# Expert weights of a mixture-of-experts encoder block: cast to bf16 while loading from f32, instead of copied to bf16 in DRAM first

## The chip, the cores and the metric

One Trainium2 chip, eight NeuronCores. Every core runs the same program on two of the sixteen sequences and reads its own copy of all weights. The metric is the device time of the slowest core in microseconds. An engine of a core runs its own stream of instructions in order: TensorE (PE), VectorE (DVE), ScalarE (ACT), GpSimd (POOL) and SyncE (SP). Transfers are issued here from SyncE's queue and from GpSimd's queue. GpSimd's can cast between types, add to their destination and take row numbers from a tile (gather, scatter). Both queues are worked by the core's 16 DMA engines.

## What is computed

```python
h = rms_norm(x, norm1_g)
z = h @ w_in                       # 1024 -> 512 | 512 | 512 | 1024 | 1024
gates = sigmoid(z[..., 1536:] + b_gate)
y_conv = conformer_conv(z[..., :512], z[..., 512:1024], ...)   # 31 taps, LayerNorm, silu, 512 -> 1024
y_pool = multiscale_pool(z[..., 1024:1536], ...)
x = x + (gates[..., :1024] * y_conv + gates[..., 1024:] * y_pool) @ w_out

h = rms_norm(x, norm2_g)
aff = softmax(h @ w_router)                     # 16 experts
top_val, top_idx = top_k(aff per expert, 256)   # per sequence of 2048 tokens
xg  = h[top_idx]
hid = silu(xg @ w_gate[e]) * (xg @ w_up[e])     # 1024 -> 1024
ye  = (hid @ w_down[e]) * top_val
x   = x + scatter_add(ye, top_idx)

x = x + sigmoid(rms_norm(x, norm3_g) @ w_pg + b_pg) * rms_norm(p @ w_ple)
out = rms_norm(x, final_g)
```

The three expert matrices are 1024 x 1024 f32 for each of 16 experts, 48 matrices of 4 MiB.

## The kernel before

All products are in bf16 with f32 accumulation. The program is a chain of segments with a barrier behind each (all engines wait until everything issued so far is done).

For each of the two sequences there are three passes over four blocks of 512 tokens. Pass A (tileA L468, transA, pairA, uA, pool_block) loads tiles of x, normalizes and transposes them and multiplies by the first 1536 columns of w_in; its weights are loaded into the tile WA by load_w (L420) from GpSimd, f32 rows cast to bf16. Pass B (convB L581, lnB) does the depthwise convolution as 31 diagonal matrices on TensorE, and the layer norm; at its start WA is loaded again, with the other 2048 columns of w_in, which pass C needs. Pass C (gateC L635, tileC L683) computes the gates for a block and then, for its four tiles of 128 tokens, the product with W_out (L671), the new residual x1 (L675), the second norm h2 and the softmax of the router. Each tile stores x1 (L696) and h2 (L700) to DRAM from SyncE's queue; the tiles x1t and h2t have two buffers each, so the next tile but one waits for these stores. The last blocks of a pass have no gates behind them.

Then comes top-k over both sequences (topk_round L836), nearly all of it on VectorE, then the expert stage. For an expert, gather (L869) fetches the 512 chosen rows of h2 with four indirect transfers from GpSimd, trgE (L882) transposes them, hidE (L907) does gate and up products (ffn1, L903), Silu on ScalarE (L914) and the product on VectorE (L915) for eight columns of 128, downE (L918) the down products (L928) for four quarters q of 128 rows, each evicted by ScalarE (L933) and VectorE (L936) into ye, which has two buffers, and scatterE (L939) adds a quarter to ACC in DRAM from GpSimd. Two scatters to the same sequence wait for each other. The weights lie in WE with two slots, one per expert in turn. At the end of the expert stage GpSimd loads Wpg and Wple for the last stage, which adds ACC to x1 and computes the gated embedding and the final norm.

Before the change the expert weights take two steps. convert_weights (L459) issues from GpSimd, spread over passes A to C of both sequences, 48 times two transfers from f32 in DRAM to bf16 in DRAM (W16). load_expert (L809) later loads these bf16 matrices into WE from SyncE's queue, 24 transfers of 256 KB an expert. The entries PERSIST and BACKGROUND let the copies run past the barriers.

The order of the instructions on each engine is found by a small list scheduler when the program is built (_schedule_seg, L145): at each step it takes, of the next 48 instructions of each engine, the one that can start first by its own cost model, and among DMA issues of an engine keeps the order in which they were written. The load for expert e+2 is written behind the scatters of expert e (L960).

Of the kernel before, what the change touches and what calls it, by code (L numbers as in the profile page):

```python
# [7 lines left out]
BF16 = mybir.dt.bfloat16  # L8
# [7 lines left out]
D = 1024  # L16
NSEQ = 2
TOK = NSEQ * S
NE = 16
# [51 lines left out]
class Prog:  # L71
# [2 lines left out]
    LAT = 0.2  # L74
    TBL = 1.3
    cur_cls = None
    PERSIST = ('w16',)
    BACKGROUND = ('cv',)

    def __init__(self, nc, stack):  # L80
        self.nc = nc
# [59 lines left out]
    def barrier(self):  # L141
        self.segs.append([])
        self.res = {k: v for k, v in self.res.items() if isinstance(k, tuple) and k[0] in self.PERSIST}

# [60 lines left out]
    def finalize(self):  # L205
# [20 lines left out]
        for si, order in enumerate(orders):  # L226
            for e in self.ENG:
                for o in order[e]:
                    waits = []
                    need = {}  # L230
                    for d in o.deps:
                        s_, v_ = self.ops[d].rec
                        if s_.startswith(self.BACKGROUND):
                            v_ = final[s_]
# [22 lines left out]
            last = si == len(orders) - 1  # L257
            snap = {s_: v_ for s_, v_ in snaps[si].items() if last or not s_.startswith(self.BACKGROUND)}
            for e in self.ENG:
# [26 lines left out]
def build(debug=False, stop_after=None):  # L286
# [3 lines left out]
    def dram(name, shape, dt, kind):  # L290
        return nc.dram_tensor(name, list(shape), dt, kind=kind).ap()
# [18 lines left out]
    out = dram("out", [TOK, D], F32, "ExternalOutput")  # L310
    X1 = dram("x1_scr", [TOK, D], F32, "Internal")
    H2 = dram("h2_scr", [TOK, D], BF16, "Internal")
    ACC = dram("acc_scr", [TOK, D], F32, "Internal")
    W16 = [dram("w16_%d" % m, [NE, D, D], BF16, "Internal") for m in range(3)]

    ARENA = 206 * K
    NXT = 3
# [12 lines left out]
    P = Prog(nc, stack)  # L330
# [17 lines left out]
    def dump(name, ap, reads, eng='sp'):  # L348
        if not debug:
# [9 lines left out]
         writes=['wr'], dma='su_wr')  # L359
# [60 lines left out]
    def load_w(dst, src, key, nk, eng='pool'):  # L420
        def emit(e):
            return [e.dma_start(out=dst[:, k, :], in_=src[k * 128:(k + 1) * 128, :]) for k in range(nk)]
        P.op(eng, emit, writes=[key], dma='w_' + key if isinstance(key, str) else 'w_' + "_".join(map(str, key)), ndma=nk)
# [3 lines left out]
         writes=['Wpool'], dma='w_Wpool', ndma=4)  # L427
# [25 lines left out]
    cntC = [0]  # L453
    hbmap = {}
    W32 = (w_eg, w_eu, w_ed)
    conv_list = [(e_, m) for e_ in range(NE) for m in range(3)]
    conv_pos = [0]

    def convert_weights(n, dep=None):  # L459
        for _ in range(n):  # L460
            if conv_pos[0] >= len(conv_list):
                return
            e_, m = conv_list[conv_pos[0]]
            conv_pos[0] += 1
            P.op('pool', lambda e, e_=e_, m=m: [e.dma_start(out=W16[m][e_, hh * 512:(hh + 1) * 512, :], in_=W32[m][e_, hh * 512:(hh + 1) * 512, :], max_dma_last_dim=2048) for hh in range(2)],  # L465
                 after=([dep] if dep is not None else []), writes=[('w16', e_, m)], dma='cv%d' % (conv_pos[0] % 4), ndma=2)

    def tileA(s, b, tl):  # L468
        r0 = s * S
        i = 4 * b + tl  # L470
        slot = cntA[0] % NXT
        hs = cntA[0] % NHB
        cntA[0] += 1
        hbmap[(s, b, tl)] = hs
        xt = XT[slot]
        src = x[r0 + i * 128: r0 + (i + 1) * 128, :]
        P.op('sp', lambda e: e.dma_start(out=xt[:], in_=src), writes=[('xtA', slot)], dma='xtA%d' % slot)
        c = rms_rstd(xt[:], hb[:, hs, :], [('xtA', slot)], [('hb', hs)])
        P.op('dve', lambda e: e.scalar_tensor_tensor(
            out=hb[:, hs, :], in0=xt[:], scalar=st[:, c:c + 1], in1=g1b[:], op0=ALU.mult, op1=ALU.mult),  # L480
            reads=[('xtA', slot), ('st', c), 'g1b'], writes=[('hb', hs)])

    def transA(s, b, jp):
        bk = P.bank()
        hss = [hbmap[(s, b, tl)] for tl in range(4)]

        def tr(e):
            r = None
            for jj in range(2):
                for tl in range(4):  # L490
                    r = e.transpose(out=psb(bk)[:, (jj * 4 + tl) * 128:(jj * 4 + tl + 1) * 128],
                                    in_=hb[:, hss[tl], (2 * jp + jj) * 128:(2 * jp + jj + 1) * 128], identity=ident_bf[:])
            return r
        P.op('pe', tr, reads=[('hb', t_) for t_ in hss] + ['ident_bf'], writes=[('ps', bk)])
        src = psb(bk).rearrange("p (j t) -> p j t", j=2)
        dst = hT[:, 2 * jp:2 * jp + 2, b * 512:(b + 1) * 512]
        if jp % 2 == 0:
            P.op('act', lambda e: e.activation(out=dst, in_=src, func=AF.Copy), reads=[('ps', bk)], writes=[('hT', b, jp)])
        else:
            P.op('dve', lambda e: e.tensor_copy(out=dst, in_=src), reads=[('ps', bk)], writes=[('hT', b, jp)])  # L500
# [19 lines left out]
    def uA(b, i):  # L520
        hTr = [('hT', b, jp) for jp in range(4)]
        bu = P.bank()
        P.op('pe', mm_hT(bu, WA, 1024 + i * 128, b), reads=hTr + ['WA'], writes=[('ps', bu)])
        dst = upad[:, i, 8 + b * 512: 8 + (b + 1) * 512]
        if i % 2 == 0:
            P.op('act', lambda e: e.activation(out=dst, in_=psf(bu), func=AF.Copy), reads=[('ps', bu)], writes=[('u', b, i)])
        else:
            P.op('dve', lambda e: e.tensor_copy(out=dst, in_=psf(bu)), reads=[('ps', bu)], writes=[('u', b, i)])  # L528
# [46 lines left out]
    def zpadA(i):  # L575
        P.op('dve', lambda e: e.memset(vpad[:, i, 0:15], 0.0), writes=[('vz', i, 0)])
        P.op('dve', lambda e: e.memset(vpad[:, i, 15 + S:VW], 0.0), writes=[('vz', i, 1)])
        P.op('dve', lambda e: e.memset(upad[:, i, 0:8], 0.0), writes=[('uz', i, 0)])
        P.op('dve', lambda e: e.memset(upad[:, i, 8 + S:UW], 0.0), writes=[('uz', i, 1)])
# [155 lines left out]
    for s in range(NSEQ):  # L735
        load_w(WA[:, :, 0:1536], w_in[:, 0:1536], 'WA', 8)
        for i in range(4):
            zpadA(i)
        for b in range(4):
            for tl in range(4):  # L740
                tileA(s, b, tl)
            for jp in range(4):
                transA(s, b, jp)
            for i in range(4):
                pairA(b, i)
            for i in range(4):
                uA(b, i)
            convert_weights(2, ('u', b, 3))
            if b >= 1:
                pool_block(b - 1)  # L750
        pool_block(3)
        if s == 0:
            dump("hT", hT[:], [('hT', b, jp) for b in range(4) for jp in range(4)])
            dump("vpad", vpad[:], [('v', b, i) for b in range(4) for i in range(4)])
            dump("upad", upad[:], [('u', b, i) for b in range(4) for i in range(4)])
            dump("dd", dd[:], [('d', b, i) for b in range(4) for i in range(4)])
        P.barrier()
        if stop_after == 'A':
            stopped = True
            break  # L760
        load_w(WA, w_in[:, 1536:3584], 'WA', 8)
        if s == 1:
            zero_acc()
        for b in range(4):
            for i in range(4):
                convB(b, i)
            convert_weights(2, ('cb', 3))
            lnB(b)
        if s == 0:
            dump("c_act", c_act[:], [('ca', b, i) for b in range(4) for i in range(4)])  # L770
        P.barrier()
        if stop_after == 'B':
            stopped = True
            break
        for i in range(3):
            loadC(s, i)
        for b in range(4):
            for j in range(8):
                gateC(b, j)
            convert_weights(2, ('mg', b % 2, 7))  # L780
            if s == 0 and b == 0:
                dump("mg", mgs[0][:], [('mg', 0, j) for j in range(8)])
            for tl in range(4):
                tileC(s, b, tl)
        P.barrier()
        if stop_after == 'C':
            stopped = True
            break
# [5 lines left out]
    WE = [[em.take("we%d_%d" % (sl, m), [128, 8, D], BF16) for m in range(3)] for sl in range(2)]  # L794
# [14 lines left out]
    def load_expert(e_):  # L809
        sl = e_ % 2  # L810
        for m in range(3):
            for k2 in range(2):
                def emit(e, m=m, k2=k2):
                    return [e.dma_start(out=WE[sl][m][:, k, :], in_=W16[m][e_, k * 128:(k + 1) * 128, :]) for k in range(4 * k2, 4 * k2 + 4)]
                P.op('sp', emit, reads=[('w16', e_, m)], writes=[('we', sl, m, k) for k in range(4 * k2, 4 * k2 + 4)],
                     dma='we%d_%d_%d' % (sl, m, k2), ndma=4)

    load_expert(0)
    load_expert(1)

    def affT_blk(i4):
# [27 lines left out]
    def trix(bk, src):  # L849
        def emit(e):  # L850
# [9 lines left out]
         reads=['idxf'], writes=['idxf'])  # L860
    P.op('dve', lambda e: e.tensor_copy(out=idxT[:], in_=idxf[:]), reads=['idxf'], writes=['idxT'])  # L861
    P.op('act', lambda e: e.activation(out=tvT[:], in_=psf(bv)[:, 0:64].rearrange("p (h c) -> p h c", h=2), func=AF.Copy),
         reads=[('ps', bv)], writes=['tvT'])
# [84 lines left out]
    for e_ in range(NE):  # L948
        sl = e_ % 2
# [216 lines left out]
```

How the kernel before makes its waits and increments, by code:

```python
                    def run(eh, waits=waits, o=o, sem=sem):  # L245
                        for s_, v_ in waits:
                            eh.wait_ge(sems[s_], v_)
                        r = o.emit(eh)
                        if isinstance(r, (list, tuple)):
                            assert o.dma is not None and len(r) == o.ndma
                            for x in r:
                                x.then_inc(sem, 16)
                        else:
                            assert o.dma is None or o.ndma == 1
                            r.then_inc(sem, 16 if o.dma is not None else 1)
# [8 lines left out]
                def runb(eh, waits=waits):  # L264
                    for s_, v_ in waits:
                        eh.wait_ge(sems[s_], v_)
```

## Time and profile before

| what | us |
|---|---|
| median of 3 runs (2805.97 to 2909.51) | 2812.83 |
| profiled execution, span of its slowest core | 2813.1 |
| spans of the eight cores in it | 2762.8 to 2813.1 |
| pass C, first sequence (365 to 710) | 345.0 |
| top-k (1452 to 1690) | 238.0 |
| expert stage (1690 to 2490) | 800.0 |

The profile is of one execution. Busy times are given per engine; PEclk is the granted clock of TensorE, 1.00 being full speed, and the DMA share is the mean busy share of the 16 DMA engines. GB/s count the bytes written. A time in brackets behind a row is the idle time of the engine before that instruction, and behind the arrow stands what ended it. SPq and POOL rows that name a DMA are the issue of a transfer, not its run; "to landing" is from issue to the signal that it has landed.

### The profile page before, as it was taken

Reading aid. Unit: us, or ns where it says so; the run is one execution under the profiler, and the core shown is the slowest. Engines: PE = TensorE matmul, PEld = TensorE weight load, DVE = VectorE, ACT = ScalarE, POOL = GpSimd, SP = SyncE. Lnnn points to the kernel's source line nnn. Section 1 sums busy time; section 2 is a strip of 40 time slices with the busy share of each in tenths; the row PEclk is TensorE's granted clock in tenths of the full one; section 3 lists DMA queues with packets and bytes.
Section 4 is the critical chain, followed back from the end, with each engine's and each line's share of the span. In section 5 each row is a group of like instructions: output and inputs, shape, how many; then the busy total and the mean of one; then the engine's idle time right before and its main releaser. Section 6 shows DMA issues by size and latency. Waiting matters only on the chain.

```text
span 2813.1 us, 28142 instructions; the slowest of 8 cores (2762.8 to 2813.1 us)
## 1 busy us (share of the span) xinstructions
PE 1867.2 (66%) x8992; PEld 854.7 (30%) x9160; DVE 1216.4 (43%) x1748; ACT 783.0 (28%) x1257; POOL 400.8 (14%) x513
## 2 busy tenths in 40 slices
PE   0869976676486953567810007989899999928775
PEld 0324333232232421233310004444444444413232
DVE  2467643343357741334349991212121212216665
ACT  2411233343430220233410001211111212127775
POOL 2010000000100100000000001221222121223453
PEclk7979988898798986888955558999999999969887
DMA  9699999976699999999983004686868787566874
GB/s 201 95 107 120 114 124 151 150 132 115 153 121 144 158 113 134 136 137 144 144 157 122 0 0 126 164 232 162 226 176 215 188 206 198 83 153 175 207 185 112
DMA packets 217298, 406.59 MB, mean 145 GB/s; under 512 B 16192, under 2 KB 119360, under 8 KB 216896
## 3 DMA queue, kind: packets, MB, share of 16 engines
q0 software_dynamic: 128352, 188.57, 52.8%
q1 hardware_dynamic: 88800, 216.20, 25.6%
q8 instruction: 76, 1.25, 0.2%
q14 instruction: 70, 0.57, 0.1%
HBM read 450.65 MB, written 192.94 MB: 229 GB/s over the span
## 4 chain that ended last, share of the span: by engine, by line
PE 48%; DVE 18%; DMA 17%; issue 7%; another core or an unknown queue 4%; ACT 3%; POOL 1%; SPq 1%; DVEq 0%; ACTq 0%; POOLq 0%
PE ps L903 15%; PE ps L506 11%; PE ps L928 7%; PE ps L592 5%; DMA x_scr<-x1t 5%; DMA h_scr<-h2t 5%; DMA xtA<-x 3%; DVE ti L839 3%; DVE affT L841 3%; DVE tv L838 3%; PE ps L605 2%; PE ps L642 2%; DMA x<-x_scr 2%; PE ps L671 1%
## 5 line engine op out<-in xcount | busy, mean ns | idle before, releaser
L506 PE MATMUL ps<-hT,WA 128*128 128x512 bf16 x1758 | 413.6, 390 | 77.3 <-DMA WA<-w_in 32.9
L903 PE MATMUL ps<-xgT,we 128*128 128x512 bf16 x2000 | 445.4, 381 | 22.7 <-DVE xgT L897 9.5
L903 PEld LDWEIGHTS ps<-xgT,we 128*128 128x128 bf16 x2048 | 198.9, 98 | 264.1 <-issue 35.4
L592 PE MATMUL ps<-vpad,dg 128*128 128x512 bf16 x970 | 229.8, 397 | 64.4 <-DVE dg L583 63.0
L506 PEld LDWEIGHTS ps<-hT,WA 128*128 128x128 bf16 x1792 | 176.7, 100 | 294.7 <-issue 101.6
L915 DVE TENSOR_TENSOR hidT<-ps,sge 128x512 bf16<-128x512 f32 x128 | 88.5, 691 | 361.0 <-PE ps L903 332.4
L928 PE MATMUL ps<-we,hidT 128*128 128x512 bf16 x1008 | 222.7, 379 | 20.8 <-DVE hidT L915 20.0
L942 POOL DMA_INDIRECT acc_scr<-ye,idxT x64 | 100.9, 1577 | 599.6 <-DVE ye L936 299.8
L914 ACT ACTIVATE sge<-ps 128x512 f32<-128x512 f32 x128 | 76.4, 597 | 344.6 <-PE ps L903 255.5
L1018 PE MATMUL ps<-Wpg,h3T 128*128 128x512 bf16 x496 | 137.5, 423 | 32.9 <-DVE h3T L1049 26.7
L592 PEld LDWEIGHTS ps<-vpad,dg 128*128 128x128 bf16 x992 | 99.5, 101 | 196.5 <-issue 90.7
L853 PE MATMUL ps<-ident_f,tv 32*128 32x32 f32 x4 | 1.0, 394 | 232.1 <-DVE ti L839 232.1
L671 PE MATMUL ps<-Wout,mg 128*128 128x512 bf16 x498 | 131.3, 419 | 22.4 <-DVE mg L660 21.5
L928 PEld LDWEIGHTS ps<-we,hidT 128*128 128x128 bf16 x1024 | 99.1, 98 | 144.5 <-issue 27.4
L583 DVE TENSOR_TENSOR dg<-ident_bf,colpack_s 128x3968 bf16<-128x3968 bf16 x32 | 136.9, 4283 | 11.5 <-PE ps L592 7.0
L642 PE MATMUL ps<-c_act,Wco 128*128 128x512 bf16 x248 | 72.8, 417 | 90.8 <-DMA WA<-w_in 73.7
L465 POOL DMA_DIRECT2D w<-w_exp_gate x32 | 24.1, 759 | 627.8 <-DVE upad L528 159.5
L877 POOL DMA_INDIRECT xg<-h_scr,idxT x64 | 62.2, 971 | 317.0 <-DVE idxT L861 297.9
L706 PE MATMUL ps<-ident_bf,h2t 128*128 128x128 bf16 x256 | 25.4, 259 | 123.0 <-DVE st L436 46.3
L897 DVE COPY xgT<-ps 128x1024 bf16<-128x1024 bf16 x32 | 22.1, 691 | 179.4 <-PE ps L889 179.4
L437 ACT ACTIVATE h2t<-x1t 128x1024 bf16<-128x1024 f32 x32 | 33.8, 1056 | 206.5 <-DMA h_scr<-h2t 102.6
L895 ACT ACTIVATE xgT<-ps 128x1024 bf16<-128x1024 bf16 x32 | 32.6, 1023 | 199.3 <-PE ps L889 199.3
(142 smaller groups left out, 2452.8 us busy)
## 6 DMA issues: line engine op xcount, KB each, us to landing
we<-w SPq DMA_DIRECT2D x384, 256.0 KB, 6.9
w<-w_exp_gate POOLq DMA_DIRECT2D x32, 1024.0 KB, 67.7
w<-w_exp_up POOLq DMA_DIRECT2D x32, 1024.0 KB, 74.6
w<-w_exp_down POOLq DMA_DIRECT2D x32, 1024.0 KB, 78.8
xtA<-x SPq DMA_DIRECT2D x40, 512.0 KB, 11.3
x_scr<-x1t SPq DMA_DIRECT2D x32, 512.0 KB, 19.9
x<-x_scr SPq DMA_DIRECT2D x32, 512.0 KB, 6.0
x<-acc_scr POOLq DMA_DIRECT2D x32, 512.0 KB, 7.7
```

Source lines behind the costliest of these rows:

```text
L506: r = e.matmul(psf(bk), lhsT=W[:, k, c0:c0 + 128], rhs=hT[:, k, b * 512:(b + 1) * 512], start=(k == 0), stop=(k == 7))
L583: P.op('dve', lambda e: e.tensor_tensor(out=dg[sl][:], in0=ident_bf[:].unsqueeze(1).broadcast_to([128, 31, 128]), in1=colpack[:, C_CW + i ...
L592: r = e.matmul(psf(bk), lhsT=dg[sl][:, k, :], rhs=vpad[:, i, b * 512 + k: b * 512 + k + 512], start=(k == 0), stop=(k == 30))
L642: r = e.matmul(psf(byc), lhsT=Wco[:, i, j * 128:(j + 1) * 128], rhs=c_act[:, i, blk], start=(i == 0), stop=(i == 3))
L671: r = e.matmul(psf(bo), lhsT=mg[:, k, tl * 128:(tl + 1) * 128], rhs=Wout[:, k, h * 512:(h + 1) * 512], start=(k == 0), stop=(k == 7))
L838: P.op('dve', lambda e: e.max(out=tv[:, c8], in_=affT[:]), reads=['affTw'] + [('affT', i4) for i4 in range(4)], writes=[('tv', r_)])
L839: P.op('dve', lambda e: e.max_index(out=ti[:, c8], in_max=tv[:, c8], in_values=affT[:]), reads=[('tv', r_), 'affTw'], writes=[('ti', r_)])
L903: r = e.matmul(psf(bk), lhsT=W[:, k, f * 128:(f + 1) * 128], rhs=xgT[:, k, :], start=(k == 0), stop=(k == 7))
L915: P.op('dve', lambda e: e.tensor_tensor(out=hidT[:, f, :], in0=psf(bu), in1=sge[s2][:], op=ALU.mult), reads=[('ps', bu), ('sge', s2)], wri ...
L928: r = e.matmul(psf(bk), lhsT=hidT[:, f, q * 128:(q + 1) * 128], rhs=Wd[:, f, h * 512:(h + 1) * 512], start=(f == 0), stop=(f == 7))
L942: P.op('pool', lambda e: e.indirect_dma_start(out=ACC, out_offset=bass.IndirectOffsetOnAxis(ap=idxT[:, hh, s_ * 16 + e_: s_ * 16 + e_ + 1] ...
L1018: e.matmul(psf(bg_), lhsT=h3T[s2][:, k * 128:(k + 1) * 128], rhs=Wpg[:, k, h * 512:(h + 1) * 512], start=(k == 0), stop=False)
```

## The change

convert_weights, its three calls and the bf16 matrices in DRAM are gone. load_expert now reads the f32 matrices themselves, from GpSimd's queue, with the cast in the transfer: six transfers an expert, each of 512 rows of 1024 elements, 2 MiB read and 1 MiB written.

```diff
-    PERSIST = ('w16',)
-    BACKGROUND = ('cv',)
+    PERSIST = ()
+    BACKGROUND = ()
...
-    W16 = [dram("w16_%d" % m, [NE, D, D], BF16, "Internal") for m in range(3)]
...
-    conv_list = [(e_, m) for e_ in range(NE) for m in range(3)]
-    conv_pos = [0]
-
-    def convert_weights(n, dep=None):
...
-            P.op('pool', lambda e, e_=e_, m=m: [e.dma_start(out=W16[m][e_, hh * 512:(hh + 1) * 512, :], in_=W32[m][e_, hh * 512:(hh + 1) * 512, :], max_dma_last_dim=2048) for hh in range(2)],
-                 after=([dep] if dep is not None else []), writes=[('w16', e_, m)], dma='cv%d' % (conv_pos[0] % 4), ndma=2)
...
-            convert_weights(2, ('u', b, 3))
...
-            convert_weights(2, ('cb', 3))
...
-            convert_weights(2, ('mg', b % 2, 7))
...
                 def emit(e, m=m, k2=k2):
-                    return [e.dma_start(out=WE[sl][m][:, k, :], in_=W16[m][e_, k * 128:(k + 1) * 128, :]) for k in range(4 * k2, 4 * k2 + 4)]
-                P.op('sp', emit, reads=[('w16', e_, m)], writes=[('we', sl, m, k) for k in range(4 * k2, 4 * k2 + 4)],
-                     dma='we%d_%d_%d' % (sl, m, k2), ndma=4)
+                    src = W32[m][e_, k2 * 512:(k2 + 1) * 512, :].rearrange("(k p) c -> p k c", p=128)
+                    return e.dma_start(out=WE[sl][m][:, 4 * k2:4 * k2 + 4, :], in_=src)
+                P.op('pool', emit, writes=[('we', sl, m, k) for k in range(4 * k2, 4 * k2 + 4)],
+                     dma='we%d_%d_%d' % (sl, m, k2))
```

The orders of TensorE, VectorE and ScalarE stay as they were. Two places of GpSimd's queue show what moves. First, the expert stage of the kernel before, from the gathers for the first two experts on (xg_111 and xg_112 are the two buffers of gathered rows, ye_117 and ye_118 those of results, acc_scr the sum in DRAM):

```order
L877 DMA xg_111<-h_scr,idxT 128x1024 x4
L877 DMA xg_112<-h_scr,idxT 128x1024 x4
L942 DMA acc_scr<-ye_117,idxT 4096x1024
L942 DMA acc_scr<-ye_118,idxT 4096x1024
L942 DMA acc_scr<-ye_117,idxT 4096x1024
L942 DMA acc_scr<-ye_118,idxT 4096x1024
L877 DMA xg_111<-h_scr,idxT 128x1024 x4
L942 DMA acc_scr<-ye_117,idxT 4096x1024
```

The same place of the changed kernel (we_0, we_1, we_2 are the tiles of gate, up and down weights):

```order
L862 DMA xg_111<-h_scr,idxT 128x1024 x4
L862 DMA xg_112<-h_scr,idxT 128x1024 x4
L927 DMA acc_scr<-ye_117,idxT 4096x1024
L927 DMA acc_scr<-ye_118,idxT 4096x1024
L927 DMA acc_scr<-ye_117,idxT 4096x1024
L927 DMA acc_scr<-ye_118,idxT 4096x1024
L799 DMA we_0_105<-w_exp_gate 128x4x1024 x2
L799 DMA we_1_106<-w_exp_up 128x4x1024 x2
L799 DMA we_2_107<-w_exp_down 128x4x1024 x2
L862 DMA xg_111<-h_scr,idxT 128x1024 x4
L927 DMA acc_scr<-ye_117,idxT 4096x1024
```

The six loads for expert e+2 now stand between the fourth scatter of expert e and the gathers for e+2, and the first scatter of e+1 stands behind both; before, the loads were on SyncE's queue.

Second, GpSimd's queue from pass A of the second sequence to the start of pass C, before (w_0, w_1, w_2 are the bf16 copies in DRAM):

```order
L422 DMA WA<-w_in 128x1536 x8
L465 DMA w_0<-w_exp_gate 1024x512 x2
L465 DMA w_1<-w_exp_up 1024x512 x2
L465 DMA w_2<-w_exp_down 1024x512 x2
L465 DMA w_0<-w_exp_gate 1024x512 x2
L465 DMA w_1<-w_exp_up 1024x512 x2
L465 DMA w_2<-w_exp_down 1024x512 x2
L465 DMA w_0<-w_exp_gate 1024x512 x2
L465 DMA w_1<-w_exp_up 1024x512 x2
L422 DMA WA<-w_in 128x2048 x8
```

and in the changed kernel, up to the loads for the first two experts:

```order
L421 DMA WA<-w_in 128x1536 x8
L421 DMA WA<-w_in 128x2048 x8
L799 DMA we_0_105<-w_exp_gate 128x4x1024 x2
L799 DMA we_1_106<-w_exp_up 128x4x1024 x2
L799 DMA we_2_107<-w_exp_down 128x4x1024 x2
L799 DMA we_0_108<-w_exp_gate 128x4x1024 x2
L799 DMA we_1_109<-w_exp_up 128x4x1024 x2
L799 DMA we_2_110<-w_exp_down 128x4x1024 x2
```

The sixteen copies between the two loads of WA are gone, and the first two experts are loaded at the start of the top-k stage, as before, but from GpSimd.

## Rows read from the trace of the kernel before

**Rows 1.** Stretches: length, busy PE, PEld, DVE, ACT, POOL, granted clock, DMA share, GB/s.

```profile
365.00:710.00 345.00, 235.72 (x1161) 107.31 (x1184) 124.11 (x285) 120.08 (x188) 15.13 (x22) 0.84 0.88 133
...
1452.00:1690.00 238.00, 4.79 (x25) 3.91 (x23) 223.05 (x160) 1.98 (x4) 0.00 (x0) 0.51 0.18 54
1690.00:2490.00 800.00, 701.54 (x3524) 330.40 (x3588) 158.92 (x238) 149.61 (x225) 168.59 (x138) 0.97 0.70 177
```

**Rows 2.** Waits of TensorE in 1027 to 1103 and 365 to 710: total, times, longest.

```profile
PE ps L642 <- DMA WA<-w_in: 73.7, 1, 73.7
...
PE ps L642 <- DVE st L722: 15.9, 1, 15.9
```

**Rows 3.** DMA issues: count, size, median us from issue to landing.

```profile
x_scr<-x1t SPq DMA_DIRECT2D x32, 512.0 KB, 19.9
...
out<-ot SPq DMA_DIRECT2D x32, 512.0 KB, 3.0
```

**Rows 4.** Timeline of a block of pass C: start us, us, engine, what.

```profile
585.29 10.12 PE L671 MATMUL ps<-Wout,mg 128*128 128x512 bf16 x40 [2.76 <-DVE mg L660]
...
596.61 0.38 SPq L696 DMA_DIRECT2D x_scr<-x1t  x1
...
612.68 0.69 DVE L675 TENSOR_TENSOR x1t<-ps,xtA 128x512 f32<-128x512 f32 x1 [10.50 <-DMA x_scr<-x1t]
...
658.35 10.48 PE L671 MATMUL ps<-Wout,mg 128*128 128x512 bf16 x39 [2.70 <-DVE mg L660]
```

**Rows 5.** Chain and timeline: first W_out products and end of each pass C.

```profile
412.80 5.32 PE ps L671 x16
...
707.02 1.28 SPq L477 DMA_DIRECT2D xtA<-x  x3
...
1142.96 8.79 PE L671 MATMUL ps<-Wout,mg 128*128 128x512 bf16 x39 [2.64 <-DVE mg L660]
...
1449.38 6.40 PE ps L827 x32
```

**Rows 6.** Timeline of TensorE in pass A of the first sequence.

```profile
129.90 22.72 PE L506 MATMUL ps<-hT,WA 128*128 128x512 bf16 x94 [7.76 <-DVE dd L540]
```

**Rows 7.** Timeline of TensorE and GpSimd over one expert.

```profile
2322.34 1.06 PE L889 MATMUL ps<-ident_bf,xg 128*128 128x128 bf16 x16
...
2327.01 27.68 PE L903 MATMUL ps<-xgT,we 128*128 128x512 bf16 x125 [1.16 <-DVE xgT L897]
...
2346.55 1.55 POOL L942 DMA_INDIRECT acc_scr<-ye,idxT  x1 [16.89 <-PE ps L903]
2348.40 1.01 POOL L877 DMA_INDIRECT xg<-h_scr,idxT  x1 [0.30 <-issue]
```

**Rows 8.** Timeline: fourth scatters of experts 0 and 14, then the next transfers.

```profile
1771.58 1.54 POOL L942 DMA_INDIRECT acc_scr<-ye,idxT  x1 [17.22 <-PE ps L903]
...
2441.36 1.55 POOL L942 DMA_INDIRECT acc_scr<-ye,idxT  x1 [16.89 <-DVE ye L936]
...
2446.64 1.75 POOL L422 DMA_DIRECT2D Wple<-w_ple  x2
...
2456.13 1.66 POOL L942 DMA_INDIRECT acc_scr<-ye,idxT  x1 [7.74 <-DVE ye L936]
...
2468.32 0.75 DVE L936 TENSOR_SCALAR ye<-ps,tvT 128x512 f32<-128x512 f32 x1 [9.65 <-DMA acc_scr<-ye,idxT]
```

**Rows 9.** Stretches with GpSimd's queue alone at work.

```profile
2448.00:2462.00 14.00, 12.72 (x60) 5.64 (x59) 2.19 (x3) 1.97 (x3) 2.04 (x2) 1.00 1.07 156
2462.00:2466.50 4.50, 2.72 (x13) 1.04 (x11) 0.00 (x0) 0.00 (x0) 0.00 (x0) 1.00 1.06 202
1045.00:1100.00 55.00, 0.00 (x0) 0.00 (x0) 0.00 (x0) 0.00 (x0) 0.00 (x0) 0.50 1.02 123
```

**Rows 10.** Timeline of TensorE: transposes of experts 0 and 1.

```profile
1701.12 3.38 PE L889 MATMUL ps<-ident_bf,xg 128*128 128x128 bf16 x32 [9.58 <-DMA xg<-h_scr,idxT]
...
1748.59 1.95 PE L889 MATMUL ps<-ident_bf,xg 128*128 128x128 bf16 x32
```

More of the change, by code:

```diff
@@ L455, in build @@
     W32 = (w_eg, w_eu, w_ed)
-    conv_list = [(e_, m) for e_ in range(NE) for m in range(3)]
-    conv_pos = [0]
-    def convert_weights(n, dep=None):
[L460 to L464, printed above, removed]
-            P.op('pool', lambda e, e_=e_, m=m: [e.dma_start(out=W16[m][e_, hh * 512:(hh + 1) * 512, :], in_=W32[m][e_, hh * 512:(hh + 1) * 512, :], max_dma_last_dim=2048) for hh in range(2)],
-                 after=([dep] if dep is not None else []), writes=[('w16', e_, m)], dma='cv%d' % (conv_pos[0] % 4), ndma=2)
     def tileA(s, b, tl):
```

## Prediction

> **What bounds the kernel now.** I read the stages first [rows 1], then the waits of TensorE in the stages where it idles [rows 2], then the time that transfers take to land [rows 3], and only then single blocks in order of time [rows 4 to 10]. The program is a chain of stages with a barrier behind each, so every stage has its own limit. Pass C (multiplication by the gates, then W_out and routing, here 365 to 710 us) has TensorE busy for 235.7 of 345 us while the 16 DMA engines are 88% busy: the copies of expert weights to bf16 run through it. The top-k stage (1452 to 1690) is VectorE's alone, 223 of 238 us, with DMA at 18%. The expert stage (1690 to 2490) is TensorE's: 701.5 of 800 us at granted clock 0.97 [rows 1]. The change thus takes DMA work out of passes A to C, which wait for DMA in places, and puts more of it into the stage that TensorE fills.
>
> **What goes: the copies.** 48 matrices, two transfers each, leave GpSimd's queue in both sequences. Three places pay for them now.
> (a) In the second sequence TensorE waits 73.7 us at the start of pass C for WA, the second half of w_in, whose load stands behind copies on GpSimd's queue; at the same place of the first sequence only 15.9 us pass, for the end of the layer norm [rows 2]. Without copies WA is loaded during pass B, so 73.7 - 15.9 = 57.8 us go.
> (b) In pass C the stores of x1 are slow: 19.9 us at the median, where a store of the same size lands in 3.0 us in the last stage, which has no copies [rows 3]. A block of four tiles shows the cost: its W_out products start at 585.29, a store of x1 is issued at 596.61, and VectorE, free 10.5 us before, can evict over that buffer only at 612.68; the next block's W_out products start at 658.35 [rows 4]. With a store of 3 to 5 us that wait goes and the block takes 73.1 - 10.5 = 62.6 us. What is late next is the chain of VectorE and ScalarE inside a tile and TensorE itself. The last block of a pass has no gates behind it; I take the same 10.5 us from its 707.02 - 658.35 = 48.7, leaving 38.2. Four blocks then take 3 x 62.6 + 38.2 = 226.0 us, where they take 707.02 - 412.80 = 294.2 in the first sequence and 1449.38 - 1142.96 = 306.4 in the second [rows 5]. That is 68.2 + 80.4 = 148.6 us.
> (c) In pass A, late x tiles delay VectorE, and TensorE idles 7.8 us in one gap [rows 6]; I take this once in each sequence, 15.6 us.
> Gain: 57.8 + 148.6 + 15.6 = 222 us. It is bounded below by (a) and (c) alone, 73 us, if the stores stay slow for other reasons, and above by a pass C that TensorE fills: 2 x (345 - 235.7) + 57.8 + 15.6 = 292 us. For pass B I take nothing.
>
> **What comes: the loads on GpSimd's queue.** Per expert the 24 loads on SyncE's queue (6.29 MB) become 6 on GpSimd's (12.58 MB read, 6.29 MB written). Their issue costs GpSimd six slots of a microsecond, hidden. The first two experts load at the start of the top-k stage; some 81 us at the rate below lie within its 238 us [rows 1], so they cost nothing.
> The other fourteen are issued in this order: fourth scatter of expert e, six loads for e+2, four gathers for e+2, first scatter of e+1. All of it goes to one queue, and the trace shows that this queue works in the order of issue: near the end of the expert stage the loads of Wpg and Wple (2.62 MB) are issued from GpSimd, the scatter behind them goes out at 2456.13, and VectorE can evict over its source only at 2468.32 [rows 8]. So the gather for e+2, 1.05 MB, will land only after the whole load.
> Why this closes a loop: in the engines' orders, which the change leaves alone on TensorE, VectorE and ScalarE, the eviction of the last quarter of expert e+1 stands behind the fourth Silu of expert e+2. Products of e+2 start 4.7 us after its transposes (2322.34 to 2327.01), and the fourth scatter of the expert before goes out 19.5 us later, at 2346.55; the next entry of GpSimd's queue follows in 1.85 us [rows 7]. With the change that next entry is the next load. So a period of the loop is: the queue's load and gather, then transposes, then half of the gate and up products, and then the next load.
> A load itself waits for the down products of expert e, which are long done; queued behind it on GpSimd are the gathers for e+2, for which TensorE's transposes wait, and the scatters of e+1, for which the evictions of that expert wait.
> Its length, from T, the issue of a fourth scatter. The sample is at 2441.36: scatter, 2.62 MB of casting loads, scatter, and the eviction at T + 27.0 us [rows 8]. Instead of 2.62 MB there now stand 6.29 MB; the casting loads run at 156 GB/s with the DMA engines full [rows 9], so + 23.5 us. The gather between adds 1.05 MB; at 202 GB/s, the rate while the scatter was in [rows 9], + 5.2 us. The eviction is then at T + 55.7, and the gather, ahead of the 0.52 MB of the scatter, lands some 2.6 us before, at T + 53.1. Transposes to products 4.7 us, and 1.4 more since TensorE has been idle: its 32 transposes took 3.38 us after an idle time and 1.95 without one [rows 10]. Then 19.5 us to the next fourth scatter. Sum: 53.1 + 4.7 + 1.4 + 19.5 = 78.7 us.
> Now a period is (2441.36 - 1771.58) / 14 = 47.8 us [rows 8], set by TensorE. It becomes idle for some 30 us of each. Fourteen periods: 14 x (78.7 - 47.8) = 432 us. Behind the last of them all is as before.
> The price of the load is bounded by neighbours: at 202 GB/s for the casts too the period is 73.4 us (+ 358 in all); at 123 GB/s, the rate of the queue while it copied and loaded WA [rows 9], and 8.5 us for the gather, it is 88.2 (+ 566). I take 156, since Wpg and Wple have the very shape of the new loads, rows of 1024 f32 elements cast into a bf16 tile.
>
> A rule of the Trainium skill prices this load differently. DMA: Bandwidth & Descriptors, section on the anatomy of one DMA on the GpSimd path, fits 2 us plus bytes over 436 GB/s. By it, 12.58 MB read would take an estimated 31 us, the period would be some 69 us and the time about 2890. The row with 156 GB/s written speaks against it, since 2.62 MB written took 17 us there.
>
> **Sum.** The profiled execution has a span of 2813.1 us; the median of the runs shown is 2812.83, so nothing has to be added around the span. 2813 - 222 + 432 = 3023 us.
>
> **Rivals.**
> 1. Not slower: GpSimd's transfers interleave, so that gathers and scatters don't wait for the whole load. It decides if a gather lands while the load behind which it was issued is still running. The products of e+2 then need only the gate and up matrices, four of the six loads, a third less: 13.4 us off the period, 65.3 us, + 245, 2836 us; should the gather's 5.2 us vanish too, 60.1, + 172, 2763 us. Against it: the scatter at 2456.13, and WA behind the copies. By the Trainium skill (DMA: Bandwidth & Descriptors, SWDGE vs HWDGE vs iDMA) one queue is all that is allocated to GpSimd, which speaks against it as well.
> 2. Faster load, at 202 GB/s: 2813 - 222 + 358 = 2949 us. For it: the DMA engines did move that much for this queue alone. Against it: that rate had a scatter in it, which casts nothing. The fit of the Trainium skill's page, above, is this rival carried further, to about 2890.
> 3. Slower load, at 123 GB/s, since all eight cores now read f32 for most of the stage: 2813 - 222 + 566 = 3157 us. Against it: that rate had writes to DRAM in it.
> 4. The gain is smaller: pass C is held by its own chain and only 73 us go, 3172 us. For it: ScalarE's and VectorE's steps in a tile stay. Against it: the wait of 10.5 us is put to the store by name.
>
> **How the numbers follow.** Forecast 0.65; rival 1 0.13, split about the 2% line on the fast side; rival 2 0.10; rival 3 0.07; rival 4 0.05. Two per cent is about what a measurement of this kernel can tell from no change: 2757 to 2869. Of rival 1 I count 0.05 faster (with a pass C at its upper bound) and 0.08 the same; the rest is slower, 0.87. The range leaves out rival 1 and half of 3 and 4: low end 2813 - 292 + 358 = 2879, high end 3160.
>
> **What would show it.** In the changed profile: a period of fourth scatters of 75 to 82 us; TensorE idle before the transposes of each expert, released by the gather; DMA near full in the expert stage and GpSimd's queue alone in it; x1 stores landing in 3 to 6 us; no wait for WA in the second pass C; block starts 62 us apart. Wrong would be a gather that lands within 20 us of its issue, a load under 33 us, or blocks of pass C still 80 us apart.

## The result and the profile after

The changed kernel takes 3004.28 us at the median (2988.76 to 3056.87 in 3 runs), the kernel before 2812.83. The ratio is 1.066, 95% interval 1.059 to 1.074: slower. In some executions the cores of one die show a lower granted clock and the time is some per cent longer, as in the 3056.87; the ratios, and all times given below, are of executions without that. The profiled execution has a span of 3002.7 us on its slowest core, 189.6 more than before. Read in stages, on the slowest core of one execution each (core 6 before, core 4 after), this is:

| piece | before | after | difference |
|---|---|---|---|
| start to first W_out products, first sequence [rows 5] | 412.80 | 412.97 | +0.2 |
| pass C, first sequence, to its end [rows 5] | 294.22 | 213.41 | -80.8 |
| pass A, second sequence | 169.15 | 157.94 | -11.2 |
| pass B and start of pass C, second sequence | 266.79 | 208.68 | -58.1 |
| pass C, second sequence, to top-k | 306.42 | 213.80 | -92.6 |
| top-k and first expert, to its fourth scatter | 322.20 | 322.36 | +0.2 |
| fourteen periods, to the fourth scatter of expert 14 [rows 8] | 669.78 | 1096.79 | +427.0 |
| behind it | 371.74 | 376.75 | +5.0 |

Up to top-k the program thus gains 242.6 us, and the expert stage loses 427. Lines of the page of the changed kernel: its length, the slices, and the queue of GpSimd.

```profile
span 3002.7 us, 27868 instructions; the slowest of 8 cores (2952.9 to 3002.7 us)
...
PEclk9979899979898999555787777777777777768898
DMA  8030022261691222910177777777777777785774
GB/s 188 29 48 9 8 91 71 71 161 36 101 161 48 71 82 99 149 22 0 31 118 120 119 118 118 119 120 118 117 122 122 118 116 119 122 171 137 204 181 121
...
q0 software_dynamic: 79200, 188.57, 39.0%
```

The first half of the slices now has less DMA work; the flat part of 7s and of 116 to 122 GB/s is the expert stage. Over its fourteen periods (columns as in [rows 1]) TensorE is busy for 672 of 1097 us, its granted clock is 0.78 at the mean, and the DMA engines are not full: neither is busy all the time.

```profile
1529.00:2626.00 1097.00, 672.09 (x3137) 312.89 (x3136) 134.96 (x196) 129.40 (x197) 208.72 (x197) 0.78 0.75 121
```

What the copies cost shows at three places. DMA issues of the changed kernel (count, size, median us to landing):

```profile
x_scr<-x1t SPq DMA_DIRECT2D x32, 512.0 KB, 5.3
...
out<-ot SPq DMA_DIRECT2D x32, 512.0 KB, 3.4
```

A store of x1 lands in 5.3 us where it took 19.9 [rows 3]. The waits for these stores, and for those of h2, in the first sequence's pass C (engine, tile and line, what it waited for: us in total, times, longest), before from 413 to 707 us:

```profile
DVE x1t L675 <- DMA x_scr<-x1t: 66.0, 8, 14.5
ACT h2t L437 <- DMA h_scr<-h2t: 55.9, 7, 18.2
```

and after from 413 to 627 us, where ScalarE no longer waits for a store of h2 at all:

```profile
DVE x1t L662 <- DMA x_scr<-x1t: 5.1, 3, 2.0
```

The chain of waits in the first sequence's pass C (start us, us, what), where four blocks begin:

```profile
412.97 5.31 PE ps L658 x16
...
474.02 3.63 PE ps L658 x16
...
533.92 5.12 PE ps L658 x16
...
595.09 5.25 PE ps L658 x16
```

Blocks follow each other in 61.1, 59.9 and 61.2 us. Before, the second of the four began here:

```profile
498.96 5.32 PE ps L671 x16
```

With the starts in [rows 4] and [rows 5] the three blocks took 86.2, 86.3 and 73.1 us: the one that the prediction read was the shortest. The last ends with the first load of the next pass, on SyncE's timeline:

```profile
626.38 1.28 SPq L464 DMA_DIRECT2D xtA<-x  x3
```

The chain in the second sequence, from its first block to its last and to the start of top-k:

```profile
993.00 3.63 PE ps L658 x16
...
1174.55 10.49 PE ps L658 x40
...
1206.80 6.59 PE ps L812 x32
```

TensorE's timeline, where pass B of the second sequence begins (at 876.17 before):

```profile
784.32 15.92 PE L579 MATMUL ps<-vpad,dg 128*128 128x512 bf16 x61 [24.29 <-DVE dg L570]
```

And the waits of TensorE from 784 to 994 us (total, times, longest). WA, 73.7 us before [rows 2], is gone from the list; the wait at that place is the layer norm's, the 15.9 us of the first sequence in [rows 2]:

```profile
PE ps L629 <- DVE st L435: 15.8, 1, 15.8
```

What the loads cost shows in one period. GpSimd's timeline (start us, us, engine, what): the fourth scatter of expert 0, then a fourth scatter and what follows up to the next, and at the end the fourth scatter of expert 14, which answer to [rows 8]:

```profile
1529.16 1.57 POOL L927 DMA_INDIRECT acc_scr<-ye,idxT  x1 [17.08 <-ACT sge L899]
...
1606.38 1.56 POOL L927 DMA_INDIRECT acc_scr<-ye,idxT  x1 [18.65 <-PE ps L888]
1607.37 2.26 POOL L799 DMA_DIRECT2D we<-w_exp_gate  x2
...
1616.81 0.95 POOL L862 DMA_INDIRECT xg<-h_scr,idxT  x1 [0.30 <-issue]
...
1660.11 1.56 POOL L927 DMA_INDIRECT acc_scr<-ye,idxT  x1 [37.34 <-issue]
1662.64 1.55 POOL L927 DMA_INDIRECT acc_scr<-ye,idxT  x1 [0.96 <-DVE ye L921]
1683.88 1.55 POOL L927 DMA_INDIRECT acc_scr<-ye,idxT  x1 [19.69 <-PE ps L888]
...
2625.95 1.55 POOL L927 DMA_INDIRECT acc_scr<-ye,idxT  x1 [19.71 <-DVE ye L921]
```

TensorE in the same period:

```profile
1615.75 13.97 PE L913 MATMUL ps<-we,hidT 128*128 128x512 bf16 x64 [1.23 <-DVE hidT L900]
1655.60 1.86 PE L874 MATMUL ps<-ident_bf,xg 128*128 128x128 bf16 x16 [25.88 <-DMA xg<-h_scr,idxT]
...
1661.58 28.65 PE L888 MATMUL ps<-xgT,we 128*128 128x512 bf16 x120 [1.26 <-ACT ye L918]
```

And stretches of it (columns as in [rows 1]): the load, the gather, the transposes, and three pieces of the products behind them.

```profile
1608.00:1650.00 42.00, 20.49 (x95) 8.88 (x92) 3.31 (x5) 2.48 (x4) 10.18 (x11) 0.79 1.06 157
1650.00:1655.50 5.50, 0.00 (x0) 0.00 (x0) 0.00 (x0) 0.00 (x0) 0.00 (x0) 0.50 1.06 290
1655.50:1661.50 6.00, 3.73 (x32) 3.25 (x32) 2.42 (x4) 3.21 (x4) 1.39 (x1) 0.50 0.19 37
1661.50:1666.50 5.00, 4.92 (x12) 1.75 (x13) 0.27 (x1) 0.00 (x0) 1.72 (x2) 0.50 0.94 134
1666.50:1671.50 5.00, 5.00 (x24) 2.24 (x23) 0.00 (x0) 0.00 (x0) 0.00 (x0) 0.97 0.40 76
1671.50:1684.00 12.50, 12.50 (x59) 5.54 (x58) 3.43 (x5) 3.56 (x6) 0.12 (x1) 1.00 0.00 0
```

The gather, issued at 1612.90 to 1616.81, lets the transposes start at 1655.60, 49.2 us after the scatter; the load ahead of it fills the DMA engines (share 1.06) at 157 GB/s written. TensorE stands idle for 25.9 us. The second scatter of the next expert goes out only at 1660.11. Its quarter is evicted behind the first copy of the transposes, on ScalarE's timeline:

```profile
1656.71 1.02 ACT L880 ACTIVATE xgT<-ps 128x1024 bf16<-128x1024 bf16 x1 [38.23 <-PE ps L874]
1657.63 0.68 ACT L918 ACTIVATE ye<-ps,tvT 128x512 f32<-128x512 f32 x1
```

So this scatter too can't go out before the gather has landed. From 1671.5 to 1684 nothing is moved at all: the next load waits behind the next fourth scatter. Over the stage the page of the profile has the wait in one row, of which 387.9 us are waits for the gather (line, operation, busy and mean ns, idle before and what ended most of it):

```profile
L874 PE MATMUL ps<-ident_bf,xg 128*128 128x128 bf16 x512 | 57.6, 303 | 401.8 <-DMA xg<-h_scr,idxT 387.9
```

### The profile page after: what moved, and what is told of

It is laid out like the page before. It is cut to its first block, busy times and chain, and to the rows that moved or that the text cites. A ratio compares the mean times of both kernels' runs of the same rounds, so it can differ in the third digit from the quotient of the medians.

```text
span 3002.7 us, 27868 instructions; the slowest of 8 cores (2952.9 to 3002.7 us)
## 1 busy us (share of the span) xinstructions
PE 1911.9 (64%) x9160; PEld 872.0 (29%) x9160; DVE 1217.7 (41%) x1748; ACT 784.9 (26%) x1257; POOL 409.3 (14%) x513
## 4 chain that ended last, share of the span: by engine, by line
PE 37%; DMA 25%; DVE 17%; issue 9%; POOL 5%; ACT 5%; another core or an unknown queue 1%; SPq 1%; DVEq 0%; ACTq 0%; POOLq 0%
DMA xg<-h_scr,idxT 19%; PE ps L888 11%; PE ps L493 11%; PE ps L579 5%; DVE ti L824 3%; DVE affT L826 3%; DVE tv L823 2%; PE ps L629 2%; PE ps L592 2%; DMA xtA<-x 2%; POOL we L799 2%; PE ps L658 2%; POOL xg L862 1%; DMA ptf<-p 1%
## 5 line engine op out<-in xcount | busy, mean ns | idle before, releaser
L888 PE MATMUL ps<-xgT,we 128*128 128x512 bf16 x2048 | 479.9, 399 | 17.6 <-ACT ye L918 15.4
L874 PE MATMUL ps<-ident_bf,xg 128*128 128x128 bf16 x512 | 57.6, 303 | 401.8 <-DMA xg<-h_scr,idxT 387.9
L888 PEld LDWEIGHTS ps<-xgT,we 128*128 128x128 bf16 x2048 | 205.7, 102 | 288.1 <-issue 76.1
L913 PE MATMUL ps<-we,hidT 128*128 128x512 bf16 x1024 | 223.6, 379 | 19.9 <-DVE hidT L900 19.9
L880 ACT ACTIVATE xgT<-ps 128x1024 bf16<-128x1024 bf16 x32 | 32.7, 1024 | 591.2 <-PE ps L874 591.2
L874 PEld LDWEIGHTS ps<-ident_bf,xg 128*128 128x128 bf16 x512 | 50.7, 140 | 412.0 <-issue 411.7
L421 POOL DMA_DIRECT2D WA<-w_in x32 | 17.1, 610 | 755.5 <-DVE st L435 422.2
L799 POOL DMA_DIRECT2D we<-w_exp_gate x32 | 34.6, 1359 | 422.0 <-issue 422.0
```

The source lines that it names most:

```text
L799: return e.dma_start(out=WE[sl][m][:, 4 * k2:4 * k2 + 4, :], in_=src)
L874: r = e.transpose(out=psb(bk)[:, kk * 512 + q * 128: kk * 512 + (q + 1) * 128], in_=xg[sl][:, q, (2 * kp + kk) * 128:(2 * kp + kk + 1) * 1 ...
L888: r = e.matmul(psf(bk), lhsT=W[:, k, f * 128:(f + 1) * 128], rhs=xgT[:, k, :], start=(k == 0), stop=(k == 7))
L913: r = e.matmul(psf(bk), lhsT=hidT[:, f, q * 128:(q + 1) * 128], rhs=Wd[:, f, h * 512:(h + 1) * 512], start=(f == 0), stop=(f == 7))
```

## The experiments

Those with two ye buffers leave the orders of TensorE, ScalarE and VectorE as they are in the changed kernel. With four (x6, x7, x9 and x10) the scheduler orders the expert stage otherwise: TensorE takes the first column of products first and not third, and ScalarE and VectorE evict the second and third quarter of an expert ahead of the copies of the next transposes, and not between and behind them, so what these kernels show is of the buffers and this order together. "Period" is the mean of fourteen, from the fourth scatter of expert 0 to that of expert 14 on the slowest core of the profiled execution; the eight cores of the changed kernel have 75.3 to 78.4, so two or three us between two kernels mean little. x2, x4 and x10 have one time each. The kernel before, beside them on the same chips, took 2791 to 2849 us.

**Each half of the change alone.** x2 drops the copies but leaves the loads where they were, on SyncE's queue and uncast. They read rows of h2 in place of weights, so the output uses other numbers. x3 keeps the copies, which nobody reads, and takes the new loads.

```diff
 x2, against the kernel before
-            convert_weights(2, ...)
...
-    ... e.dma_start(out=WE[sl][m][:, k, :], in_=W16[m][e_, k * 128:(k + 1) * 128, :]) ...
+    ... e.dma_start(out=WE[sl][m][:, k, :], in_=H2[m * 1024 + k * 128:m * 1024 + (k + 1) * 128, :]) ...
 x3, against the changed kernel
+            convert_weights(2, ...)
```

> The copies are gone as in the changed kernel, but the loads are on SyncE's queue again, 24 of 256 KB an expert, uncast; since no bf16 copy exists, they read rows of the stored h2 in place of weights, so the expert stage computes with other numbers. Theory (gain and loss are separate): passes A to C end at 1207 us as in the changed kernel, the expert stage takes 47.8 us an expert as before, time 2813 - 243 = 2570, between 2555 and 2590. Rival (part of the gain was only pushed on, or was there because the loads had left SyncE's queue): above 2620.

> The copies of the kernel before stay, written for nobody, and the loads are those of the changed kernel. Theory (the two terms add): passes A to C as before (top-k starts near 1450 us), period of fourth scatters 78.3 us, time 2813 + 427 + 5 = 3245, between 3225 and 3265. Rival (copies and casting loads hinder each other, or the loss depends on the state the earlier stages leave): more than 25 us off that.

x2: 2576.72 us, period 48.46; the kernel before took 2805.2 beside it, so 228.5 us less, and top-k starts at 1202.30, about where it does in the changed kernel. The gain is there without the new loads: taking out the copies makes it. x3: 3196.41 and 3209.72 us, some 42 under what was expected, period 76.46; by its own mark of 25 us the rival was right. Two things lie in this. The fourth scatter of expert 0 goes out at 1752.94 on its slowest core, 18.6 earlier than in [rows 8]; and the periods of its eight cores run from 70.3 to 76.7, where the changed kernel has 75.3 to 78.4. Why is open. The halves then leave -228.5 + 391 to 404 = +163 to +176 us, where the whole change has +190: sign and bulk stand.

**Is it the length of the load, or only that it is on GpSimd's queue?** x4 keeps the six transfers an expert on GpSimd's queue with the same bytes written, but reads bf16 rows of h2 (other numbers again), so that nothing is cast and half as much is read.

```diff
-                    src = W32[m][e_, k2 * 512:(k2 + 1) * 512, :].rearrange("(k p) c -> p k c", p=128)
+                    src = H2[m * 1024 + k2 * 512:m * 1024 + (k2 + 1) * 512, :].rearrange("(k p) c -> p k c", p=128)
```

> The six loads of the changed kernel stay on GpSimd's queue, in the same order and with the same bytes written, but read bf16 rows (of the stored h2, in place of weights), so that nothing is cast and half as much is read; the expert stage computes with other numbers. Theory (the load's length is its cast, 12.58 MB read at about 300 GB/s): 6.29 MB at 300 GB/s take 21 us instead of 40, the period is 78.3 - 19 = 59 us (56 to 63), time about 2735. Rival (the length comes from GpSimd's descriptors or its queue, not from the cast): period 75 us or more, time above 2950.

2695.14 us, period 56.87. The gathers behind the load, in the rows of DMA issues of x4 (1600 to 2300 us):

```profile
xg<-h_scr,idxT POOLq DMA_INDIRECT x48, 18.8
```

They land in 18.8 us; in the changed kernel (1560 to 2560 us) in 39.9:

```profile
xg<-h_scr,idxT POOLq DMA_INDIRECT x52, 39.9
```

21.1 us less to the landing of the gather, 21.5 us less in the period: the length of the load passes into the period one for one. x4 takes out the cast and half of the bytes read together, so which of the two makes the load long is not told.

**What closes the loop behind the load?** x1 issues the gathers for expert e+2 before its load, which takes the gather's wait away and leaves the scatters behind the load.

```diff
     gather(0)
+    gather(1)
     for e_ in range(NE):
-        if e_ + 1 < NE:
-            gather(e_ + 1)
...
         if e_ + 2 < NE:
+            gather(e_ + 2)
             load_expert(e_ + 2)
```

> The gathers for e+2 are issued before the load for e+2 instead of behind it; nothing else moves. Theory (the loop is closed by GpSimd's one queue, whichever of its transfers stands last): the first scatter of e+1 still stands behind the whole load and lands no earlier, the bank of the third quarter is evicted no earlier, so the products of e+2 start within 2 us of where they did. Period of fourth scatters 76 to 79 us (78.3 in the changed kernel), time 2970 to 3010. Rival (TensorE waits for the gather, as the profile's releaser says): the gather lands within 12 us of its issue, the products wait only for gate and up weights, some 34 us after the fourth scatter, period about 57 us, time about 2700.

2860.86 and 2858.8 us, period 68.16: between the two. TensorE's timeline of x1 in a period that began with a fourth scatter at 1869.06:

```profile
1894.62 1.05 PE L874 MATMUL ps<-ident_bf,xg 128*128 128x128 bf16 x16 [1.40 <-ACT ye L918]
...
1906.87 6.71 PE L888 MATMUL ps<-xgT,we 128*128 128x512 bf16 x24 [8.37 <-DMA we<-w_exp_up]
1921.55 20.73 PE L888 MATMUL ps<-xgT,we 128*128 128x512 bf16 x83 [7.97 <-ACT ye L918]
```

The transposes are early now. After 32 products TensorE waits at 1913.6 for a PSUM bank, which an eviction holds that itself waits for a scatter, 24.37 us on ScalarE's timeline:

```profile
1920.71 0.69 ACT L918 ACTIVATE ye<-ps,tvT 128x512 f32<-128x512 f32 x1 [24.37 <-DMA acc_scr<-ye,idxT]
```

That is 51.7 us behind the fourth scatter, 4.0 before the T + 55.7 of the prediction; but 32 of the 128 products run before it, so what is still to come of the first half of them takes less, and the next fourth scatter goes out 68.3 us behind the last. The gather is worth 10 us of the 30.5 and not the whole.

x6 adds two more ye buffers to x1, so that no eviction waits for a scatter of its own expert.

```diff
-    ye = [em.take("ye%d" % i, [128, D], F32) for i in range(2)]
+    ye = [em.take("ye%d" % i, [128, D], F32) for i in range(4)]
...
-        ys = q % 2
+        ys = q
```

> The kernel of x1_gather_first (the gathers for expert e+2 before its load) with four ye buffers in place of two, so that no eviction of an expert waits for a scatter of the same expert. Theory (after the gathers are moved, what closes the loop is a scatter queued behind the load that holds a ye buffer, the eviction that waits for the buffer and the PSUM bank that the next products wait for): the wait of the products for the eviction at L918 (8.0 us in x1) and of the eviction for the scatter (24.4 us) are gone, and the period of the fourth scatters falls from 68.2 us to what the GpSimd queue itself carries, 52 to 60 us; time 2640 to 2760. Rival (the length of the load itself closes the loop: its products wait for the last matrix of the load whoever holds the buffers): the period stays over 64 us, 2800 or more.

2781.96 and 2772.71 us, period 63.37: between the two again. The wait for the eviction is gone. What is left is the wait for the load itself, of which x1 already shows 8.37 us (x6, TensorE):

```profile
1856.53 3.57 PE L888 MATMUL ps<-xgT,we 128*128 128x512 bf16 x8 [6.05 <-DMA we<-w_exp_gate]
1868.68 29.05 PE L888 MATMUL ps<-xgT,we 128*128 128x512 bf16 x120 [8.58 <-DMA we<-w_exp_up]
```

The load issued behind a fourth scatter at 1830.72 brings the up weights only at 1868.7, and the next fourth scatter follows at 1895.06: 38.0 us of load and 26.4 of products, 64.3 in this period. So three limits lay behind one another in the changed kernel: the gather hid the scatter that holds a buffer, and both hid the weights.

**The load spread over the period.** x5 takes x1 and strews the six transfers between the scatters, one ahead of the first, one each behind the second and the third, and three behind the gathers; x7 is x5 with four ye buffers.

```diff
 x5, against x1
...
+        more = e_ + 2 < NE
+        if more:
+            load_expert(e_ + 2, (0,))
         for q in range(4):
...
             scatterE(e_, q)
-        if e_ + 2 < NE:
-            gather(e_ + 2)
-            load_expert(e_ + 2)
+            if more and q in (1, 2):
+                load_expert(e_ + 2, (q,))
+        if more:
+            gather(e_ + 2)
+            load_expert(e_ + 2, (3, 4, 5))
```

> The same six casting loads, but strewn through GpSimd's queue: one before the first scatter of expert e, one behind the second, one behind the third, then the fourth scatter, the gathers for e+2 and the other three. Theory (the loss is waiting behind one long load, not the load's bytes): no scatter stands behind more than two loads while TensorE has work, the queue is nearly always full, and the period falls to what its transfers take together, 40 + 5 + 4 x 2.6 = 56 us, 55 to 62 with latencies; time 2570 + 14 x (56 to 62 - 47.8) = 2685 to 2770, clearly faster than before. Rival (eight cores reading f32 weights can't be served faster): the period stays above 72 us, time above 2900.

> The kernel of x5_split_load (gathers first, load strewn between the scatters) with four ye buffers in place of two. In x5 TensorE's only long wait of a period is 11.2 to 11.6 us for the eviction at L920, which waits for a scatter behind half of the load. Theory (that wait is the whole rest over the period without a load on GpSimd's queue, 58.75 against 48.46 us): the period falls to 47 to 51 us and the time to 2560 to 2625, faster than the kernel before by 6 to 9%. Rival (the queue's own bytes, six casting transfers, four gathers and four scatters in an expert, are as long as the period): the period stays at 56 or more, 2690 or more.

x5: 2731.18 and 2728.93 us, period 58.75, ratio to the kernel before 0.976 (0.967 to 0.985): faster, though not surely by 2%. So the loads that made the kernel slower leave it faster, with the gain of the copies, when they stand elsewhere in the queue. x7: 2719.28 and 2727.45, period 58.48; here the rival was right. The fourteen periods of x5 and of x7 as stretches:

```profile
1528.00:2350.00 822.00, 642.50 (x3078) 293.00 (x3133) 136.23 (x196) 130.46 (x196) 209.42 (x193) 0.91 0.96 158
```

```profile
1525.00:2344.00 819.00, 657.94 (x3191) 311.11 (x3190) 140.37 (x200) 134.09 (x199) 209.31 (x193) 0.90 0.97 159
```

The DMA engines are busy for 96 and 97% of the time, at the rate that the load has alone (157). TensorE's wait of x5, for an eviction, only turns in x7 into one for the gather:

```profile
1808.08 23.05 PE L890 MATMUL ps<-xgT,we 128*128 128x512 bf16 x94 [11.24 <-ACT ye L920]
```

```profile
1832.79 3.25 PE L876 MATMUL ps<-ident_bf,xg 128*128 128x128 bf16 x32 [11.11 <-DMA xg<-h_scr,idxT]
```

x10 is x7 with half of each load (the second halves of the matrices are not loaded from expert 2 on).

```diff
-                if 2 * m + k2 not in parts:
+                if 2 * m + k2 not in parts or (e_ >= 2 and k2 == 1):
```

> The kernel of x7_split_four_ye with three of the six transfers of every expert from the third on (the second halves of the matrices are not loaded again, so the output uses other weights). Theory (x5 and x7 stand at 58.5 us because the queue's own transfers fill the engines): the period falls to TensorE's 47 to 51 us and the time to 2560 to 2630. Rival (the period comes from the order of scatters and gathers, whatever the load): it stays at 55 or more.

2563.05 us, period 47.14, as expected: TensorE is the bound again, at full clock, and the engines are at 0.76.

```profile
1523.00:2183.00 660.00, 622.65 (x3187) 291.03 (x3186) 138.91 (x198) 132.43 (x199) 177.55 (x153) 1.00 0.76 132
```

**Copies where nothing waits for DMA.** x8 is x5 with five experts' weights copied to bf16 as before, but only in pass B, behind the load of WA, and in top-k; x9 has four ye buffers besides.

```diff
+    PRE = (2, 5, 8, 11, 14)
...
         load_w(WA, w_in[:, 1536:3584], 'WA', 8)
+        convert_halves(4, 'cv%d' % s)
...
+            if b < 3:
+                convert_halves(2, 'cv%d' % s, ('cb', 3))
             lnB(b)
...
     load_expert(1)
+    convert_halves(10, 'cv2')
```

> The kernel of x5_split_load, but the weights of five experts (2, 5, 8, 11, 14) are copied to DRAM as bf16 as in the kernel before, 10 half matrices in each of pass B of the two sequences, behind the load of WA, and 10 in the top-k stage behind the first two experts' loads, and loaded uncast from SyncE; none is copied in passes A and C. Theory (in the expert stage the GpSimd queue's transfers fill 96.6% of the 16 engines, so every expert taken off it gives back 58.75 - 48.46 = 10.3 us, and copies at those places cost nothing): 51 us less than x5, 2665 to 2700, 3.5 to 5% below the kernel before. Rival (the copies push into the passes after them, or the uncast loads share the engines with the queue as badly): 2720 or more.

> The kernel of x8_hybrid_two_ye with four ye buffers. Theory: with the queue relieved, the buffers decide again whether TensorE waits for a scatter, so a little less than x8, 2640 to 2690. Rival (as from x5 to x7, the wait goes over to the gathers): within 10 us of x8.

x8: 2683.82 us at the median of three, ratio to the kernel before 0.955 (0.945 to 0.964), period 55.74, 3.0 less than x5 where 51 / 14 = 3.7 was expected. x9: 2661.17 us at the median of four, ratio 0.945 (0.937 to 0.953), period 54.02. This is the fastest kernel with all its weights loaded. The copies' price at these places is too small to see: the fourth scatter of expert 0 is issued at 1533.62 in x8 and at 1528.06 in x5, 5.6 us later with 30 transfers of 1 MiB, where the eight cores of the changed kernel alone lie between 1518.98 and 1546.87.

## Why the prediction was right

It said 3023 us, slower, by a gain of 222 and a loss of 432; measured are 3004.28, 242.6 and 427.0. Direction and mechanism held, the gain was 20.6 too small, and the closeness of the period has luck in it. Term by term:

(a) The wait for WA: 57.8 us predicted, 58.1 measured over pass B and the start of pass C. Right, and for the reason given: the layer norm's 15.8 us are what is left.

(b) Pass C: 148.6 predicted, 80.8 + 92.6 = 173.4 measured. The mechanism is the one named, since x1's stores land in 5.3 us and blocks take 60 to 61; the term was mis-sized, too small by 24.8. One wait of 10.5 us was taken out of the shortest of three blocks and out of the last, which left blocks of 62.6 and a last of 38.2; a last block takes 626.38 - 595.09 = 31.3 and 1206.80 - 1174.55 = 32.3, and about half of the 24.8 lies there. The one long wait for a store of x1 was not all that the copies caused: over the pass VectorE waited 66.0 us for stores of x1 and ScalarE 55.9 for those of h2, which the prediction did not count.

(c) Pass A: 15.6 predicted, one gap in each sequence; 11.2 measured in the second, and in the first nothing: the first W_out products start at 412.97 as they did at 412.80. The gap in [rows 6] was real, but something else took its place; what it was stays open.

The period: 78.7 predicted, 78.34 measured (77.5 in the one shown), by two errors that cancel. The rate of the load was right, 157 GB/s against 156. The gather landed at T + 49.2 and not 53.1: the first load is issued 1.0 us behind the scatter, not 1.85, and the gather, with the scatter behind it, moved at 290 GB/s, not 202. Where the rest of the 3.9 us lies is open. Transposes to products took 6.0 us where 6.1 stood. Then 22.3 us passed to the next fourth scatter, not 19.5: TensorE, idle for 25.9 us, ran its transposes and the first 5 us of its products at a granted clock of 0.50, 1.2 GHz, 12 products there against 24 in the next 5 us. The prediction had priced the low clock for the transposes alone.

The loop of the prediction, load and gather, transposes, half of the products, next load, is what the changed kernel does, and x4 shows that the load's length passes into it. What lies behind the gather was not understood: x1's theory let the products of e+2 wait for the eviction just as long without the gather's wait, but 32 of them go ahead of it and the period is 10 us less, and x6 shows the weights' own landing as a third limit. One sign of the prediction did not come: DMA was to be near full in the expert stage, and its share is 0.75, since the queue stands empty while the next load waits for the next fourth scatter. Over the whole stage it is full only when the load is spread, 0.96 in x5.

Behind the last period 0 was predicted and 5.0 measured; no run looked into it.

Rival 1 (transfers interleave) is out: gathers behind the load land in 39.9 us, behind a shorter one in 18.8. That agrees with the Trainium skill, DMA: Bandwidth & Descriptors, section SWDGE vs HWDGE vs iDMA, by which GpSimd has a single queue. Rival 2 (faster load) is out with 157 GB/s. The fit of the Trainium skill, DMA: Bandwidth & Descriptors, section on the anatomy of one DMA, from which an estimated 31 us for the load had been worked out, does not hold for these casting loads: 6.29 MB at 157 GB/s are 40.1 us. Rival 3 (slower load) is out by the same 157 GB/s. Rival 4 (a smaller gain) is out: x2, without the copies, takes 228.5 us less.

## What to carry to other kernels

A cast inside a load saves a copy, but here it put the load on GpSimd's queue: look at what stands behind it there. Here gathers and scatters waited for all of it, and the price was the load's length in every period, though the DMA engines were busy for 0.75 of the time. Spread a long transfer between the short ones of the queue that something waits for, then compare the transfers' sum with the period. A background copy was cheap where no stage waits for a transfer (here pass B and top-k), and dear where stores release buffers (here pass C).

## What was not expected of the hardware

In pass C the engines were 88% busy with the copies [rows 1], and stores of 0.5 MB took 19.9 us in place of 5.3. In x3 the landing time of the gathers behind the load, from 1900 to 2500 us, differs between cores and is alike in pairs: 33.6 and 33.5 us on cores 0 and 1, 36.7 on 2 and 3, 38.6 and 38.0 on 4 and 5, 32.3 and 32.5 on 6 and 7; in the changed kernel the pairs are alike too, but all eight are at 37.6 to 39.9. What two such cores share was not tried. And TensorE's idle time cost more than itself: behind 25.9 us without work the granted clock was 0.50 from 1655.5 to 1666.5, and the transposes and the first 12 products ran at that.
